# Where the down units of the third and fourth chunk stand in the weight stream of a ConvFFN

## The diff under test

```diff
-DOWNS = {c: [c - 2] for c in range(2, NC - 2)} | {NC - 1: [NC - 4, NC - 3], NC: [NC - 2], NC + 1: [NC - 1]}
+DOWNS = {c: [c - 2] for c in range(2, NC + 2)}
...
         def at_turn(c):
 
-            return UNIT[f"up{c + 1}", turn_unit(c)] if c < NC - 1 else UNIT["down", CHUNKS[NC - 3][0]]
+            return UNIT[f"up{c + 1}", turn_unit(c)] if c < NC - 1 else UNIT["down", CHUNKS[NC - 2][0]]
...
                         down_unit(f0 + i)
-                    if d == NC - 4:
+                    if d == NC - 3:
                         ab_turn(NC - 1)
```

## The computation

```python
up = rmsnorm(x, g_ffn) @ w_up                       # [tokens, 2 * 2816]
a, b = up[..., :D_FF], up[..., D_FF:]
a_ext = jnp.concatenate([conv_hist, a], axis=1)
conv = conv_b + sum(a_ext[:, j:j + T] * conv_w[j] for j in range(3))
x = x + (jax.nn.silu(conv) * b) @ w_down
# after the layer: y = rmsnorm(x, g_final)
```

## Where the time went without the edit

| what | before |
|---|---|
| median of 3 runs | 333.18 us (332.1 to 333.23) |
| the profiled execution, its time | 332.42 us |
| its span (core 7, the slowest; cores 324.6 to 330.9 us) | 330.9 us |
| PE / DVE / ACT busy share | 94% / 71% / 62% |
| DMA share, 240 to 310 us, in stretches of 10 us | 0.92 to 1.01 |
| stream of weights | 133 issues of 512 KB |
| last product of PE ends | about 321.0 us |
| one unit of 4 blocks on PE, split / direct | 1.39 / 1.72 us |

### One profiled run, no edit

How to read it: one execution, slowest core, us unless ns; L and a number is a source line. 1 busy time by engine, 2 the same in 40 slices (tenths; PEclk the granted TensorE clock), 3 DMA queues, 4 the chain that set the end, 5 groups by cost and what they waited for, 6 DMA issues and landing times.

```text
span 330.9 us, 5551 instructions; the slowest of 8 cores (324.6 to 330.9 us)
## 1 busy us (share of the span) xinstructions
PE 312.0 (94%) x1679; PEld 223.3 (68%) x1679; DVE 233.4 (71%) x348; ACT 204.1 (62%) x314; POOL 39.1 (12%) x66
## 2 busy tenths in 40 slices
PE   5999999999999999999899999999999999979980
PEld 3777788888888879887566876555555555565440
DVE  0786597987748477405979567978878858578870
ACT  3684685636455586426878567789584755574442
POOL 3021004134470112200000000000000000000000
PEclk9999999999969999999999999999999999999996
DMA  6999621576947484329999996699999999999401
GB/s 148 308 332 309 240 69 59 131 183 198 247 128 241 150 244 141 129 83 273 316 343 332 330 336 229 187 290 336 330 338 322 304 332 330 341 313 335 151 1 38
DMA packets 22204, 78.14 MB, mean 236 GB/s; under 512 B 2828, under 2 KB 2844, under 8 KB 21920
## 3 DMA queue, kind: packets, MB, share of 16 engines
q1 hardware_dynamic: 21184, 75.47, 72.1%
q0 software_dynamic: 992, 2.33, 2.2%
HBM read 75.83 MB, written 1.96 MB: 235 GB/s over the span
## 4 chain that ended last, share of the span: by engine, by line
PE 72%; DMA 7%; DVE 6%; ACT 6%; SPq 5%; issue 3%; ACTq 0%; DVEq 0%
PE ps L625 30%; PE ps L626 15%; DMA w_raw<-stream 6%; SPq L532 4%; PE ps L619 4%; PE ps L676 3%; PE ps L679 3%; PE ps L693 3%; ACT w_hi L1111 3%; DVE w_lo L1415 2%; PE ps L644 1%; PE ps L646 1%; PE ps L645 1%; DMA x_raw<-x_by_feature 1%; DVE conv L1713 1%
## 5 line engine op out<-in xcount | busy, mean ns | idle before, releaser
L1415 DVE TENSOR_TENSOR w_lo<-w_raw,w_hi 128x1024 fp32r<-128x1024 f32 x118 | 142.1, 1238 | 38.8 <-ACT w_hi L1111 37.5
L1111 ACT ACTIVATE w_hi<-w_raw 128x1024 fp32r<-128x1024 f32 (+1 forms) x119 | 119.2, 1045 | 28.5 <-DMA w_raw<-stream 27.3
L625 PE MATMUL ps<-w_hi,xt_hi 128*76 128x512 f32 (+1 forms) x88 | 37.2, 427 | 0.0
L625 PE MATMUL ps<-w_hi,xt_lo 128*76 128x512 f32 (+1 forms) x88 | 32.8, 378 | 0.0
L625 PE MATMUL ps<-w_lo,xt_hi 128*76 128x512 f32 (+1 forms) x88 | 25.6, 377 | 0.0
L619 PE MATMUL ps<-w_raw,xt 128*76 128x512 f32 (+1 forms) x48 | 20.7, 556 | 0.0
L625 PEld LDWEIGHTS ps<-w_hi,xt_lo 128*76 128x76 f32 x88 | 12.8, 145 | 8.0 <-issue 2.8
L625 PEld LDWEIGHTS ps<-w_hi,xt_hi 128*76 128x76 f32 x88 | 12.8, 145 | 8.0 <-issue 2.8
L626 PE MATMUL ps<-x_hi,w_hi 128*128 128x288 f32 x64 | 17.3, 298 | 0.0
L626 PE MATMUL ps<-x_lo,w_hi 128*128 128x288 f32 x64 | 17.3, 297 | 0.0
L626 PE MATMUL ps<-mem_hi,w_hi 128*128 128x256 f32 x64 | 17.0, 300 | 0.0
(11 more groups left out here) (332 smaller groups left out, 640.2 us busy)
## 6 DMA issues: line engine op xcount, KB each, us to landing
w_raw<-stream SPq DMA_DIRECT2D x133, 512.0 KB, 13.5
x_raw<-x_by_feature SPq DMA_DIRECT2D x8, 288.0 KB, 8.7
cst<-constants SPq DMA_DIRECT2D x1, 1448.0 KB, 15.8
mem_raw<-mem_by_feature SPq DMA_DIRECT2D x1, 1024.0 KB, 21.2
conv_a<-a_tok POOLq DMA_DIRECT2D x5, 152.0 KB, 6.9
w_raw<-stream SPq DMA_DIRECT2D x2, 256.0 KB, 5.6
x_own_sb<-x_own POOLq DMA_DIRECT2D x1, 304.0 KB, 10.2
g_fin<-g_final POOLq DMA_DIRECT2D x1, 304.0 KB, 9.5
```

The source lines that it names most:

```text
L625: return mm(out, x, w, start=start, stop=stop, skip_group_check=shared) if moves else (mm(out, w, x, start=start, stop=stop, skip_group_ch ...
L1111: return nc.scalar.activation(out, x, ACT.Copy, scale=scale)
L1415: return nc.vector.tensor_tensor(out, x, f32(hi), ALU.subtract)
```

## Measured

Slower: a run takes 1.3% more time than it did.

The changed kernel takes 337.02 us (median of 4 runs, 336.12 to 338.5); the kernel before took 332.96 us in the same comparison (332.1 to 333.23). The ratio is 1.0131, with a 95% interval of 1.0087 to 1.0175: slower by 0.9 to 1.75%. The profiled execution took 337.55 us, with a span of 336.0 us on core 1, its slowest core; the spans of the cores lie between 328.7 and 336.0 us.

A forecast was written before the change was run, and what follows sets the result against it. The DMA stream sets the pace until about 310 us, then DVE's chains of chunks 4 and 5 and PE's remaining units; DVE's count to 320.2 us plus 2.8 us ends PE 2.0 us later: 335.2 us, range 333.2 to 337.4.

The forecast's parts named there:

- the stream and its end would not move: DMA stream, full and setting the pace until about 310 us: neither its bytes nor its end move.
- PE's wait of 2.0 us at chunk 4's transposes: PE at chunk 4's transposes: the 2.0 us wait goes, as four down units now stand ahead of them.
- DVE's order of work: DVE before chunk 4's and 5's chains: low parts come first, seven not four before chunk 4; PE ends 323.0, not 321.0.
- The count along DVE: DVE from 297.2 us: seven low parts 8.1 us, chunk 4's chain 5.45, five low parts 5.76, chunk 5's chain 3.7; 320.2 us.
- the sum: End of PE: 320.2 us on DVE, then 2.8 us for down5, near 323.0 instead of 321.0; +2.0 us in all.
- The delay of chunk 3's silu: ACT at chunk 3's silu: waits for place -12, now to be split; starts near 294.8 instead of 293.35, 1.4 us later.
- The last two units: PE at down5 after chunk 5's chain: two split units, 2.8 us, ending near 323.0 us.
- the idle PE ahead of them: PE ahead of down5: some 3 us of idle time.
- The other side: Low parts earlier on DVE, PE keeps its 2.0 us from the transposes: 331.3 us; faster by over 0.5% given 0.10.

## Afterwards

### Why the prediction was right, and where it was short

**The main cause of the measured outcome.** The change moved `at_turn` of chunks 4 and 5, from which ACT and DVE count how many units they split ahead of an elementwise chain, and left the leads as they were. DVE therefore made the last three low parts of the stream (3.5 us) ahead of chunk 5's chain instead of behind it. And the place up to which ACT splits ahead of chunk 3's silu stayed, but the unit there had been a direct one and had now to be split, so the silu waited for it. Chunk 5's hid_lo was done at 321.35 us instead of 315.29 us. With the new order of the stream kept and only these two leads cut, the kernel took 1.0013 times the time before (0.9990 to 1.0036), against 1.0131 for the change. With the lead of chunk 5 alone cut it took 1.0058 (1.0028 to 1.0088), with that of chunk 3 alone 1.0094 (1.0063 to 1.0124): the two parts, 0.73% and 0.37%, add up to nearly all of it, though the second rests on three executions and its interval overlaps that of the change (1.0087 to 1.0175).

**The direction and the mechanism: right.** It was forecast that the stream and its end would not move, that PE's wait of 2.0 us at chunk 4's transposes would go, and that DVE's order of work would cost more than that. After the change the DMA share is 0.96 to 1.01 in stretches of 10 us from 240 to 310 us (0.92 to 1.01 before), the transposes do not wait, and from 298.45 us to the start of chunk 5's convolution DVE waits only for ACT's two steps inside chunk 4's chain, 0.65 us each. The count along DVE holds in each piece: seven low parts 8.03 us (forecast 8.1), chunk 4's chain 5.4 us from 306.48 to 311.91 (5.45), five low parts 5.76 us, chunk 5's chain 3.8 us from 317.59 to 321.35 (3.7). The Trainium skill, "PSUM — Partial Sum Buffer", section "Engine vs sequencer instructions", says that the queues of VectorE and ScalarE are strictly first in, first out; the trace agrees, as chunk 5's inputs lay ready from 314.5 us (a_t, 314.18 and 0.27 us long) while DVE went on with low parts until 317.6 us.

**The size: 2.0 us forecast, 4.06 us measured by the medians.** The 337.02 us lie in the forecast range of 333.2 to 337.4 us, but near its upper end, and the change is twice the one forecast. In the two profiled executions the end of PE moved by 5.15 us, from 320.99 to 326.14. Two terms of the sum were too small.

- The delay of chunk 3's silu was put at 1.4 us: the landing of the twelfth unit from the end of the stream (place -12), 293.7 us, was interpolated between two neighbours in the old order. In the profiled execution after the change that unit was there only at 295.08 us, and DVE began its low parts at 298.45 us, not 297.2: 1.25 us more. The start of low parts can't simply be added to the end, though. With the silu one unit earlier the low parts began 3.9 us earlier, but DVE then stood 1.98 us for the seventh unit from the end, so that chunk 4's chain gained only 1.9 us between those two executions, 1.1 us of which is an earlier landing. The prediction had treated this delay as passing through in full; the stream hides most of it.
- The last two units were put at 2.8 us. They took 4.54 us, 1.7 us more, and 1.6 us more than the 2.94 us of the same 12 products in the kernel before. The sum had the idle PE ahead of them (some 3 us forecast, 2.64 us measured) and priced the units behind it at full clock. The windows show a granted clock of 1.00 from 315 to 320 us and 0.72 from 320 us on, a mixture of 2.4 and 1.2 GHz. With products added ahead of them, so that PE was busy over that stretch, the same 12 products took 2.93 us.

Together they make 2.95 us, and with the forecast 2.0 us that is 4.95 of the 5.15 us. The rest is the 0.25 us between hid_lo and the first product behind it, which the sum left out.

An estimate from the spans of that execution: with 1.6 us less core 1 would have taken 334.4 us and still have been the slowest, as the next one, core 4, took 333.8 us. That the time of the kernel falls when the low clock is taken away was not shown: with added products ahead of the last two units, and nothing else, the ratio was 1.0129 (1.0085 to 1.0173, two executions). The slowest core of the profiled one had lost its clock earlier, behind a wait of 3.99 us, so that hid_lo came 1.24 us later, and the added products held PE until 0.77 us after hid_lo. With the silu one unit earlier as well, the ratio was 1.0066 (1.0045 to 1.0086), as against 1.0094 (1.0063 to 1.0124) for that silu alone: the intervals overlap.

The Trainium skill, "TensorE: Matmul & The Clock Gate", section "What's actually happening", describes the two levels of 1.2 and 2.4 GHz, idle and busy, with nothing between; by that, a mean of 0.72 is a change of level inside the stretch, and this agrees with products of 0.63 us amid others of 0.39 us.

**Why the same low parts cost so little in the old order.** In the kernel before, PE ended 5.7 us after chunk 5's hid_lo and needed 2.94 us for the last two units and some 0.25 us to start on them, so there were 2.5 us of slack. Three more low parts ahead of that chain, in the old order, delayed hid_lo by 3.4 us, the end of PE by 0.89 us and the time by 0.21% (-0.03 to 0.46%), with PE waiting 0.79 us. The change took those 3.5 us and, with chunk 3's silu 2.7 us late, moved hid_lo by 6.06 us: 3.6 us beyond the slack. There PE stood idle, and on core 1 it lost its clock; with the 1.6 us of that the sum is 5.2 us, against 5.15 measured at the end of PE. With the silu one unit earlier hid_lo still came 4.2 us late (319.50 us). Slack is used up once, and the second delay is paid in full.

**The other side.** The strongest way to a faster kernel was that PE would keep the saved 2.0 us, for a time of 331.3 us (333.18 less 2.0 is 331.2). With both leads cut, the best case for the order among those measured, nothing of it was kept: the ratio is 1.0013, and PE ended at 320.9 us against 321.0 us. The last of its waits, 1.26 us, was for the first of the three low parts that DVE makes behind chunk 5's hid_lo; from there, at 317.5 us, PE had work to its end. DVE in turn had stood 2.10 us for the seventh unit from the end to land and be split, and the seven low parts up to that unit stood ahead of chunk 4's chain. While this program of DVE sets the end, moving units of PE within the stream does not shorten it.

### What to carry to other kernels

Where engines count their lead over one another in places of a shared order, a change of that order changes every lead counted from a place that moved: write down, before and after, which splits stand ahead of each elementwise step on each engine, and look for places that turned from "nothing to do" into work. Ask then how much slack the step has at its consumer, as a first delay may cost nothing and the second its whole length. Price the work behind a new idle stretch of TensorE at the lower clock as one case (here 4.54 us in place of 2.94 us for 12 products), and look at all cores, since the slowest sets the time.

### What the hardware showed unexpectedly

The clock fell on some cores and not on others for idle stretches of much the same length. In the changed kernel five cores waited 2.64 to 2.67 us ahead of the last two units. On cores 0 and 1 the last 12 products then took 4.36 and 4.54 us, on cores 2, 3 and 5 2.96 to 2.97 us, the time at full clock. Core 1 had kept the full clock behind its wait of 3.61 us in down2, while cores 4 and 6 lost it there behind 2.95 and 3.15 us (0.82 and 0.56 from 295 to 300 us). With chunk 5's lead alone cut, core 2 lost the clock after a wait of 3.94 us (0.63 from 295 to 300 us, 0.69 from 300 to 305 us). And with the silu one unit earlier and products added ahead of the last two units, core 7 had a granted clock of 0.66 from 310 to 315 us although its waits just before, with work between them, were only these two (timeline of PE):

```profile
308.37 0.32 PE L1029 MATMUL ps<-cst,a_tok 76*128 76x76 f32 x2 [0.84 <-DVE hidden L1723]
309.59 0.42 PE L625 MATMUL ps<-w_hi,hid_hi 128*76 128x512 f32 x1 [0.77 <-DVE hid_lo L1418]
```

With both leads cut, waits of 0.42 and 0.76 us at the same place left the clock at 1.00. No run here isolates what decides between the two.
